# Small products of zeros between the panels of the FFN loops, and dilated attention's norm kept as per-token columns

### Which function is being tuned?

```python
def rms_norm(x, g):
    y = x * lax.rsqrt(jnp.mean(x * x, axis=-1, keepdims=True) + EPS)
    return y * g

def swiglu(h, w_gate_up, w_down):
    gate, up = jnp.split(h @ w_gate_up, 2, axis=-1)
    return (jax.nn.silu(gate) * up) @ w_down

def head_rms_norm(t, g):        # t: 64 values of one head
    y = t * lax.rsqrt(jnp.mean(t * t, axis=-1, keepdims=True) + EPS)
    return y * g

def dilated_attention_mixer(h, w_qkv, q_gain, k_gain, w_o, rel_bias):
    qkv = (h @ w_qkv).reshape(b, s, 3, 3, 16, 64)
    for g, (window, dil) in enumerate(((128, 1), (512, 4), (2048, 16))):
        q = head_rms_norm(qkv[:, :, g, 0], q_gain[g])
        k = head_rms_norm(qkv[:, :, g, 1], k_gain[g])
        v = qkv[:, :, g, 2]
        o, l = dilated_group_attention(q, k, v, bias_g, dil, (window // 2) // dil)
    ...
    return o @ w_o
```

### What was edited?

In the FFN loop TensorE calls `border` ahead of each of the three panels of a chunk. It adds a product of zeros to bank 4, in one of six forms chosen by the panel and the number of the FFN. `zeros` is a float32r tile of 128x128; `z` is the same tile read as float32. `E` is 64.

Dilated attention's norm becomes late. The squares are summed after its first panel, as two columns of PSUM with one token per partition (even and odd tokens). Values are scaled by the column as they are copied; for queries and keys the epsilon of the head norm is scaled instead, by token.

```diff
--- before.py
+++ after.py
@@ -82,7 +82,10 @@
 
             st["split"] = kind == "norm" and todo[len(stages) + 1][0] not in ("fourier", "s5")
 
-            st["late"] = kind == "norm" and todo[len(stages) + 1][0] == "ffn"
+
+
+            st["late"] = kind == "norm" and todo[len(stages) + 1][0] in ("ffn", "dilated")
+            st["cols"] = kind == "norm" and todo[len(stages) + 1][0] == "dilated"
             st["after_ffn"] = kind == "norm" and bool(stages) and stages[-1]["kind"] == "ffn"
             st["freed"] = freed
             freed += st["late"] and not st["after_ffn"]
@@ -457,7 +460,10 @@
         da.v = da.take(2 * NG * 2 * S).rearrange("p (b g m s) -> p b g m s", b=2, g=NG, m=2)
         da.sq = da.take(2 * 2 * S).rearrange("p (b n) -> p b n", b=2)
         da.rk = da.take(2 * UNITS).rearrange("p (b n) -> p b n", b=2)
-        da.take(2 * 2 * S - 2 * UNITS)
+
+        da.rstd = da.take(2)
+        da.eps = da.take(2 * 2).rearrange("p (w t) -> p w t", w=2)
+        da.take(2 * 2 * S - 2 * UNITS - 6)
         da.rq = da.take(2 * NG * UNITS).rearrange("p (b g m t e) -> p b g m t e", b=2, g=NG, m=2, t=2)
         da.sc = da.take(3 * 2 * S).rearrange("p (b n) -> p b n", b=3)
         da.pt = da.take(2 * 2 * S).rearrange("p (b n) -> p b n", b=2)
@@ -871,7 +877,8 @@
 
                 a.activation(warm[:, :], eps[:, :], ACT.Sqrt)
                 a.wait_ge(ss_ready, n + 1)
-                a.activation(rstd[:, :], bank[SUMS_BANK[st["late"]]][:, 0:S], ACT.Sqrt, bias=eps[:, 0:1],
+                root, sums = (da.rstd, slice(0, 2)) if st["cols"] else (rstd[:, :], slice(0, S))
+                a.activation(root, bank[SUMS_BANK[st["late"]]][:, sums], ACT.Sqrt, bias=eps[:, 0:1],
                              scale=1.0 / D).then_inc(rms_ready, 1)
                 if st["late"]:
                     return
@@ -1043,8 +1050,10 @@
                     else:
                         if hb >= 2:
                             a.wait_ge(o_ready, UNITS * (hb - 1))
-                        a.activation(da.v[:, hb % 2, i - QK], b[:, :].rearrange("p (m n) -> p m n", m=2),
-                                     ACT.Copy).then_inc(v_copied, 1)
+                        for m in range(2):
+                            ins = a.activation(da.v[:, hb % 2, i - QK, m], b[:, m * S:(m + 1) * S], ACT.Copy,
+                                               scale=da.rstd[:, m:m + 1])
+                        ins.then_inc(v_copied, 1)
                     if i % 2 == 0 and 2 <= i <= QK:
 
                         c, g = hb * QK + i - 2, i // 2 - 1
@@ -1052,12 +1061,20 @@
                         if hb >= 2:
                             a.wait_ge(sc_biased, UNITS * (hb - 1))
 
-                        a.activation(da.rq[:, hb % 2, g].rearrange("p m t e -> p (m t e)"), bank[(p - 1) % 3][:, 0:UNITS], ACT.Sqrt,
-                                     bias=eps_head[:, 0:1]).then_inc(qk_rms_ready, 1)
+                        rq, rk, ss_q, ss_k = (r.rearrange("p (m t e) -> p m t e", m=2, t=2) for r in (
+                            da.rq[:, hb % 2, g].rearrange("p m t e -> p (m t e)"), da.rk[:, c // 2 % 2],
+                            bank[(p - 1) % 3][:, 0:UNITS], bank[(p - 1) % 3][:, UNITS:2 * UNITS]))
+                        if c == 0:
+                            a.wait_ge(rstd_ready, st["hn"] + 1)
+                        for qt in range(2):
+                            ins = a.activation(rq[:, :, qt], ss_q[:, :, qt], ACT.Sqrt, bias=da.eps[:, 0, qt:qt + 1])
+                        ins.then_inc(qk_rms_ready, 1)
                         if c >= 4:
                             a.wait_ge(qk_ready, c - 2)
-                        a.activation(da.rk[:, c // 2 % 2], bank[(p - 1) % 3][:, UNITS:2 * UNITS], ACT.Sqrt, bias=eps[:, 0:1],
-                                     scale=1.0 / E).then_inc(qk_rms_ready, 1)
+                        for qt in range(2):
+                            ins = a.activation(rk[:, :, qt], ss_k[:, :, qt], ACT.Sqrt, bias=da.eps[:, 1, qt:qt + 1],
+                                               scale=1.0 / E)
+                        ins.then_inc(qk_rms_ready, 1)
 
                 def exp(u):
                     a.wait_ge(neg_ready, u + 1)
@@ -1079,9 +1096,11 @@
                     a.wait_ge(o_copied, UNITS * (b + 1))
                     a.activation(h_hi[:, 2 * b:2 * b + 2, :], h[:, 2 * b:2 * b + 2, :], ACT.Copy).then_inc(o_hi_ready, 1)
 
-                a.wait_ge(e_loaded, 16 * 5)
                 for p in range(PANELS):
-                    split(n0 + p + 2)
+                    if p:
+                        split(n0 + p + 2)
+                    else:
+                        a.wait_ge(e_loaded, 16 * 5)
                     evacuate(p)
                 last = n_units - UNITS
                 for u in range(last):
@@ -1335,6 +1354,12 @@
                             v.wait_ge(sq_added, done)
                     split(st["n0"] + 2)
                 v.wait_ge(rms_ready, n + 1)
+                if st["cols"]:
+
+                    for w, e in enumerate((E * EPS, EPS)):
+                        v.tensor_scalar(da.eps[:, w], bank[SUMS_BANK[True]][:, 0:2], e / D, e * EPS, ALU.mult, ALU.add)
+                    v.reciprocal(da.rstd, da.rstd).then_inc(rstd_ready, 1)
+                    return
                 v.reciprocal(rstd[:, :], rstd[:, :]).then_inc(rstd_ready, 1)
                 v.wait_ge(rstd_ready, n + 1)
                 if st["late"]:
@@ -2041,6 +2067,25 @@
                                 last.then_inc(sums_ready, 1)
                     last.then_inc(panel_done, 1)
 
+                def border(k):
+
+                    z = zeros[:, :].bitcast(F32)
+                    form = (k + f) % 6
+                    if form == 0:
+                        t.matmul(bank[4][:, 0:1], z, z[:, 0:1], start=False, stop=True, skip_group_check=True)
+                    elif form == 1:
+                        t.matmul(bank[4][0:32, 0:2], z[:, 0:32], z[:, 0:2], start=False, stop=True, skip_group_check=True)
+                    elif form == 2:
+                        for _ in range(2):
+                            t.matmul(bank[4][:, 0:2], zeros[:, :], zeros[:, 0:2], start=False, stop=True, skip_group_check=True)
+                    elif form == 3:
+                        t.matmul(bank[4][:, 0:2], z[0:E, :], z[0:E, 0:2], start=False, stop=True, skip_group_check=True)
+                    elif form == 4:
+                        t.matmul(bank[4][:, 0:32], z, z[:, 0:32], start=False, stop=True, skip_group_check=True)
+                    else:
+                        for _ in range(2):
+                            t.matmul(bank[4][:, 0:2], z, z[:, 0:2], start=False, stop=True, skip_group_check=True)
+
                 project(n0, 0, parts=(h_lo_ready, 4 * st["hs"]))
                 t.wait_ge(const_set, 4)
                 for b in range(4):
@@ -2056,8 +2101,11 @@
                         p = hidden_panel(n0, c)
 
                         t.wait_ge(act_ready, i * 2 + (f * FFC + c - 1))
+                        border(3 * c)
                         project(p, 2 * c, i, 6)
+                        border(3 * c + 1)
                         project(p + 1, 2 * c + 1, i, 6)
+                        border(3 * c + 2)
                         down(c - 1, p + 2, i)
                 down(FFC - 1, n0 + 32)
 
@@ -2252,6 +2300,8 @@
 
                     t.wait_ge(qk_sq_ready, c + 2)
                     t.wait_ge(qk_copied, c + 2)
+                    if c == 0:
+                        t.wait_ge(e_loaded, 16 * 5)
                     for w in range(2):
                         for m in range(2):
                             for qt in range(2):
@@ -2347,10 +2397,15 @@
                     if tiles[-1] == KT - 1:
                         last.then_inc(panel_done, 1)
 
-                t.wait_ge(rms_ready, st["hn"] + 1)
-                t.wait_ge(e_loaded, 16 * 5)
                 for p in range(PANELS):
                     panel(p)
+                    if p == 0:
+                        t.wait_ge(sq_added, 3 * (st["hn"] - st["whole"]))
+                        for qt in range(2):
+                            last = t.matmul(bank[SUMS_BANK[True]][:, qt:qt + 1], h[:, 0, qt::2], ones[:, 0:1],
+                                            start=True, stop=True)
+                        last.then_inc(ss_ready, 1)
+                t.wait_ge(rstd_ready, st["hn"] + 1)
                 for u in range(alone):
                     if u % 2 == 0:
                         scores(u)
```

### What did one profiled run look like?

How to read it: one execution, slowest core, us unless ns; L and a number is a source line. 1 busy time by engine, 2 the same in 40 slices (tenths; PEclk the granted TensorE clock), 3 DMA queues, 4 the chain that set the end, 5 groups by cost and what they waited for, 6 DMA issues and landing times.

```text
span 2637.0 us, 54521 instructions
## 1 busy us (share of the span) xinstructions
PE 2526.9 (96%) x23166; PEld 2469.3 (94%) x23166; DVE 1783.4 (68%) x2299; ACT 1251.6 (47%) x1468; POOL 213.4 (8%) x246
## 2 busy tenths in 40 slices
PE   8999669999999899999999999999999999999998
PEld 7999669998999889999999999999999998999998
DVE  5988956565555665656666568976566557986655
ACT  5444434334566553344344346565334335665433
POOL 5000240003000100000000000600000000320000
PEclk9999889999999899999999999999999999999999
DMA  5553024555677735534545544434555554434553
GB/s 211 192 189 109 18 82 174 179 188 173 176 173 174 172 129 179 187 135 177 189 171 196 188 159 160 145 134 173 181 188 178 189 190 149 150 137 154 182 183 120
DMA packets 65839, 430.76 MB, mean 163 GB/s; under 512 B 8288, under 2 KB 11360, under 8 KB 15904
## 3 DMA queue, kind: packets, MB, share of 16 engines
q1 hardware_dynamic: 58864, 410.30, 43.3%
q0 software_dynamic: 6000, 17.46, 4.6%
q10 hardware_dynamic: 832, 0.92, 0.1%
HBM read 426.45 MB, written 1.15 MB: 162 GB/s over the span
## 4 chain that ended last, share of the span: by engine, by line
PE 88%; DVE 7%; ACT 3%; issue 1%; DMA 0%; DVEq 0%; ACTq 0%
PE psum L1989 26%; PE psum L1991 26%; PE psum L1990 26%; DVE w_lo L1313 1%; ACT w_hi L841 1%; PE psum L2022 1%; PE psum L2185 1%; PE psum L2091 1%; PE psum L2332 1%; PE psum L2320 1%; PE psum L2310 1%; PE psum L2276 0%; DVE h L1346 0%; PE psum L2074 0%; DVE rstd L1338 0%
## 5 line engine op out<-in xcount | busy, mean ns | idle before, releaser
L1989 PE MATMUL psum<-h_hi,w_hi 128*128 128x256 f32 x4320 | 1220.0, 282 | 20.9 <-DVE h_lo L1351 15.0
L1991 PE MATMUL psum<-h_hi,w_lo 128*128 128x256 f32 x4320 | 1211.2, 280 | 0.0
L1990 PE MATMUL psum<-h_lo,w_hi 128*128 128x256 f32 x4320 | 1210.6, 280 | 0.0
L841 ACT ACTIVATE w_hi<-raw 128x2048 fp32r<-128x2048 f32 x387 | 740.7, 1914 | 885.2 <-PE psum L1991 885.2
L1313 DVE TENSOR_TENSOR w_lo<-raw,w_hi 128x2048 fp32r<-128x2048 f32 x387 | 886.5, 2291 | 392.6 <-ACT w_hi L841 392.4
L1989 PEld LDWEIGHTS psum<-h_hi,w_hi 128*128 128x128 f32 x4320 | 814.8, 189 | 30.4 <-issue 25.7
L1990 PEld LDWEIGHTS psum<-h_lo,w_hi 128*128 128x128 f32 x4320 | 816.0, 189 | 0.7 <-issue 0.5
L1991 PEld LDWEIGHTS psum<-h_hi,w_lo 128*128 128x128 f32 x4320 | 815.5, 189 | 0.0
L1989 PE MATMUL psum<-act_hi,w_hi 128*128 128x256 f32 x1536 | 430.0, 280 | 0.7 <-DVE act_lo L1869 0.7
L1991 PE MATMUL psum<-act_hi,w_lo 128*128 128x256 f32 x1536 | 429.3, 280 | 0.0
L1990 PE MATMUL psum<-act_lo,w_hi 128*128 128x256 f32 x1536 | 428.9, 279 | 0.0
(11 more groups left out here) (329 smaller groups left out, 2374.3 us busy)
## 6 DMA issues: line engine op xcount, KB each, us to landing
raw<-in_panels SPq DMA_DIRECT2D x387, 1024.0 KB, 4.8
arena<-bias_by_distance POOLq DMA_DIRECT2D x32, 384.0 KB, 6.4
x<-in_x SPq DMA_DIRECT2D x1, 1024.0 KB, 5.7
arena<-in_s_cbd POOLq DMA_DIRECT2D x4, 256.0 KB, 3.0
arena<-in_s_b SPq DMA_DIRECT2D x1, 1024.0 KB, 15.2
arena<-in_s_c SPq DMA_DIRECT2D x1, 1024.0 KB, 17.1
hidden<-in_s_cbd POOLq DMA_DIRECT2D x4, 256.0 KB, 3.0
arena<-arena POOLq DMA_DIRECT2D x32, 32.0 KB, 1.9
```

The lines of the kernel that those rows point to most:

```text
L841: a.activation(w_hi[:, s, :], raw[:, s, :], ACT.Copy).then_inc(hi_ready, 1)
L1989: t.matmul(o, w[0], xin[0], start=start, stop=False, skip_group_check=True)
L1990: t.matmul(o, w[0], xin[1], start=False, stop=False, skip_group_check=True)
L1991: return t.matmul(o, w[1], xin[0], start=False, stop=stop, skip_group_check=True)
```

### How fast was the old version?

| | |
|---|---|
| time, median of 2 runs | 2635.53 us |
| the profiled execution's own time, and its span | 2638.81 us, 2637.0 us |
| TensorE busy | 2526.9 us (96%) |
| VectorE busy, ScalarE busy | 1783.4 us (68%), 1251.6 us (47%) |
| share of TensorE in the chain that ended last | 88% |
| from one matmul's start to the next, in an FFN (around 540 us) | 0.12 us |
| granted clock of TensorE, 434 to 610 us; 626 to 628 us | 1.00; 0.50 |
| an ordinary 256-column matmul, mean of one | 0.28 us |

### What was expected?

The prediction took TensorE to bound the kernel where the change acts: 44 us for borders, less 9 us of wait, plus 1 us on ScalarE, about 35 us more, 2670 us, range 2646 to 2703.

### Did it help?

The kernel now needs 2.5% more time.

The kernel after takes 2701.88 us (median of 2 runs, 2701.16 to 2702.59) against 2635.53 us before: a ratio of 1.0248, with a 95% interval of 1.0222 to 1.0275. It is slower by 66 us. The profiled execution took 2701.16 us, with a span of 2699.4 us against 2637.0 us; the two profiled executions are only 62.4 us apart, because the one before lay 3 us above its median.

A forecast was written before the change was run, and what follows sets the result against it.

The forecast's parts named there:

- TensorE is the bound and every border is paid in full: In the FFN loops matmuls start every 0.12 us without a gap, so a product between two panels costs its full time.
- The price of a record with 128 weight columns: In the small products between FFN panels, each record with 128 weight columns was to cost 0.05 to 0.06 us.
- The switch: At FFN borders, 0.2 us for going from and back to large products, only for 32 columns and for 64 rows.
- The term foreseen for 64 rows: The FFN border product that uses 64 rows of the array was to cost about 0.28 us each time.
- The strongest way to slower: All 240 border calls pay 0.2 us of switching: some 75 us, near 2702 us; slower by over 2% had chance 0.24.
- The norm of dilated attention: First panel starts from unnormalised values, 9 us less; 60 more short ScalarE instructions, partly on the chain, 1 us back.
- the wait that was to remain: At the start of dilated attention, about 1.4 us of TensorE's wait should remain under the new order.
- 44 us foreseen for the borders: In the FFN loops, the six forms together cost 1.1 us, over 40 rounds 44 us.
- the likeliest case: For the whole kernel, about 35 us more, ending at 2670 us.
- A change within 2%: The whole kernel's time stays within 2% of before; chance 0.74.

### Why the prediction came out as it did

**The main cause.** The kernel became 66 us slower because 240 borders of small products stand in a stream of matmuls that never waits, and each record with 128 weight columns costs 0.11 us there, as much as a large matmul. The price follows the width of the weights: 0.03, 0.06 and 0.11 us for 32, 64 and 128 weight columns, and with 128 weight columns it is the same from one moving column to 128. With the borders taken out and the norm kept in columns the kernel took 2631.36 us, 7 us less than before; with them 2701.88 us. The borders add 79 us by their starts, and 8.6 us come back through a shorter spacing in 40 panels.

**TensorE is the bound and every border is paid in full: right.** The large matmuls follow each other 0.118 us apart, and the eight FFNs grew by 70.9 us, the borders' sum less what the spacing gave back. No other engine hid anything.

**The price of a record with 128 weight columns, set at 0.05 to 0.06 us: wrong, and the step that failed.** It measured 0.11 us. The four forms that use the whole array were predicted at 0.11, 0.11, 0.14 and 0.22 us and took 0.22, 0.22, 0.22 and 0.45 us. Nothing in this is paid once for each border, as four records cost twice what two did. The price had been scaled from a row of 32 records with 64 weight columns in 1.05 us, 0.033 us each. Those products alternate between the two halves of the array's columns; when products with 64 weight columns were put on one half alone, each record cost 0.06 us. So the row most likely showed two loads side by side (the same products on both halves and on one were not compared), and for 128 columns on the whole array, twice the width and nothing beside it, the factor is 0.11 / 0.033 = 3.4 and not about two. The other row, a float32 product of 256 columns that cost its two records of 0.22 us and no more (in a run with such products at the borders, 0.43 us for the two), could not show the load, since a record that moves columns for 0.22 us covers a load of 0.11 us.

The Trainium skill, "TensorE: Matmul & The Clock Gate", section "LDWEIGHTS (loading the stationary operand)", gives the time of a weight load as the number of columns divided by 1.2, in ns, whatever the number of rows; worked out from it, the estimates are 107, 53 and 27 ns for 128, 64 and 32 columns. The runs agree: 0.11, 0.06 and 0.03 us, and 64 rows with 128 columns cost 0.11 us as 128 rows did. The Trainium skill, "TensorEngine Tiling (Array Packing)", section "Key Properties", says that different tiles can load and multiply in parallel. The 0.033 us against 0.06 us agrees with it.

**The switch, 0.2 us for the two forms on a part of the array: the mechanism was right, the size too small.** Products with 32 weight columns cost 0.35 us, of which 2 x 0.03 us are records and 0.29 us the switch. With 64 rows it is 0.51 - 0.22 = 0.29 us. The four forms on the whole array paid no switch, float32 or float32r. The Trainium skill, "TensorEngine Tiling (Array Packing)", section "Key Properties", says that a change of tiling mode drains TensorE; these two forms are the ones that change it. The term foreseen for 64 rows, 0.28 us, was also below its own rule, 0.2 us and two records at 0.05 to 0.06 us; over 40 rounds that is about 1 us.

**The strongest way to slower, that each call pays the 0.2 us of switching: its time, 2702 us, is the time measured, and its reason is not the one.** Only two forms of six pay the switch. The rest of what it stood for is the loading of weights. A scenario that hits the number is no evidence for its mechanism; the forms have to be read one by one. The upper end of the range, 2703 us, was close to this scenario's time, and the measured time lies 1 us inside it: that is luck.

**What one form gives back: not in the sum.** Behind 39 of 40 one-column products the 48 matmuls of the next panel stood 0.1133 us apart instead of 0.1178 us, 0.22 us less in the panel and so the whole price of the product; the next border, of another form, brought 0.1178 us back. With one short panel more, at the end of an FFN, 40 such panels make 8.6 us.

**The norm of dilated attention, set at 9 us less and 1 us back: right in direction, somewhat too large.** By the traces the stretch became 5.4 us shorter. Its start brought 6.4 us: from the last matmul of the FFN to the first sums over heads took 27.6 us before (616.16 to 643.75) and 21.2 us after (632.83 to 654.0). The 9.0 us between the FFN and the first panel went as foreseen, but the wait that was to remain had not been taken off them: it is 2.0 us instead of the 1.4 us assumed, the sums follow it, and a stretch of 3.4 us at half the granted clock stands behind it just as before. ScalarE gives more back than 1 us, though it got 40 more instructions and not 60: in dilated attention the chain that ended last runs six times over the square roots, the copy of the values and a panel's split, and there it has grown. Two views of that chain, before and then after (start us, us, what):

```profile
705.90 1.28 ACT L1055
707.18 0.01 issue
707.20 0.27 ACT arena L1055
707.46 0.16 ACT arena L1059
707.62 0.49 ACT arena L1071
708.11 1.81 ACT w_hi L841
```

```profile
716.39 1.28 ACT L1070
717.67 0.01 issue
717.68 0.03 ACT arena L1070
717.71 0.13 issue
717.85 0.26 ACT arena L1070
718.10 0.31 ACT arena L1075 x2
718.41 0.49 ACT arena L1088
718.90 1.81 ACT w_hi L847
```

From the load of the table to the split of the panel it takes 2.21 us before and 2.51 us after, and six panels of dilated attention are 0.3 us longer each by TensorE's starts, 1.8 us together. Another 0.2 us went back in a panel that had the short spacing before. In the other direction 1.0 us came from the clock: late in dilated attention the granted clock was 0.50 for 13.7 us before (from 904.7 us) and for twice 3.4 us after (from 918.2 and 925.1 us). With the same norm and one-column products at all borders it was 0.50 for 13.7 us there again, so this 1.0 us is not shown to be the norm's, and the norm alone is worth 4.4 to 5.4 us.

**The total.** The two errors have the same sign: 44 us foreseen for the borders and 70.9 us found in the FFNs; 8 us foreseen for the norm and 5.4 us found. Another 3 us of the profiled span went in stretches without a change. The measured time was at the upper end of the range, and the likeliest case, 35 us slower, was little more than half of what came. A change within 2%, which had been held the likeliest, did not come.

### What carries over to other kernels?

In a stream of matmuls that never waits, price a small product by the load of its weights, not by the columns it moves: here 0.11 us for each record of 128 weight columns, twice that for a float32 product, and 0.29 us more when it uses a part of the array and its neighbours the whole. When a rate is taken from rows of small products, look first at whether they alternate between parts of the array, as a record cost 0.033 us in products that alternated between two halves and 0.06 us on one half alone. A norm that can be applied after the products lets the first panel run at once, but the chain that makes it then has to fit behind one panel, and the engine that takes over the scaling pays for it where it is on the chain.

### What did the runs show of the hardware that was not expected?

The same large matmuls run at one of several steady spacings at full granted clock: 0.1178 us nearly everywhere in the kernel before, 0.1133 us in some panels. A small product between them can change it, and the large matmuls of an FFN did not change it back. It is not the only thing that can: with the borders taken out, seven panels behind the first FFN had the short spacing too. With a one-column product ahead of every panel in the loops 237 of 240 changed it, to short and to long in turn. With one for each FFN the short spacing came in two FFNs of eight and held for 31 panels, 6.6 us each; that kernel took 2608.01 us, 1.3% less than the kernel before, and spread over 28 us from run to run. What decides whether a product changes the spacing was not found.
